# A two-layer encoder trunk: both layers in one block of all engines, a Strassen difference built from one sequence, and two orders moved in the attention

**Profile.** The page is one execution under the profiler, slowest core; times in us unless marked ns, Lnnn a source line. Parts: engine busy times, 40 slices in busy tenths (PEclk is TensorE's granted clock), DMA queues, the critical chain, the costliest instruction groups (busy, mean ns, idle before and its releaser), DMA issues. The chain is left out here.

```text
span 2374.4 us, 37592 instructions
## 1 busy us (share of the span) xinstructions
PE 2298.0 (97%) x14600; PEld 2096.6 (88%) x14600; DVE 1255.8 (53%) x2026; ACT 897.5 (38%) x1891; POOL 1241.2 (52%) x1029
## 2 busy tenths in 40 slices
PE   7999989999999999999998998999999999999998
PEld 7999878998999999999997878888778888888886
DVE  5221467459444444444457468855854444444444
ACT  5125666444222222222234446654532222222222
POOL 1344387545555555555533347764555555555551
PEclk9999999999999999999999999999999999999999
DMA  5131002422111111111112000023211111111111
GB/s 205 46 115 55 22 19 76 138 85 58 54 50 54 45 50 54 54 54 50 51 41 69 18 3 1 2 81 94 72 49 54 54 53 45 54 54 49 54 54 75
DMA packets 186352, 137.25 MB, mean 58 GB/s; under 512 B 7233, under 2 KB 176082, under 8 KB 186178
## 3 DMA queue, kind: packets, MB, share of 16 engines
q1 hardware_dynamic: 186048, 134.77, 18.3%
q10 hardware_dynamic: 130, 0.09, 0.0%
HBM read 121.69 MB, written 12.85 MB: 57 GB/s over the span
## 5 line engine op out<-in xcount | busy, mean ns | idle before, releaser
L2286 POOL TENSOR_TENSOR w_lo<-stage,w_hi 128x512 fp32r<-128x512 f32 x374 | 505.7, 1356 | 617.4 <-ACT w_hi L2282 615.2
L2282 ACT ACTIVATE w_hi<-stage 128x512 fp32r<-128x512 f32 x374 | 233.3, 629 | 564.8 <-PE PS L173 564.5
L2652 DVE TENSOR_TENSOR hT<-hT,PS 128x528 f32<-128x528 f32 (+1 forms) x384 | 266.9, 696 | 311.8 <-PE PS L173 311.3
L171 PE MATMUL PS<-x_hi,w_lo 128*128 128x264 f32 (+2 forms) x1092 | 353.0, 323 | 10.3 <-DVE x_lo L568 5.1
L171 PE MATMUL PS<-s_hi,w_lo 128*128 128x264 f32 (+1 forms) x1104 | 353.4, 320 | 4.1 <-DVE s_lo L2604 3.1
L173 PE MATMUL PS<-s_hi,w_hi 128*128 128x264 f32 (+1 forms) x1104 | 353.8, 320 | 0.0
L172 PE MATMUL PS<-s_lo,w_hi 128*128 128x264 f32 (+1 forms) x1104 | 352.7, 319 | 0.0
L172 PE MATMUL PS<-x_lo,w_hi 128*128 128x264 f32 (+2 forms) x1092 | 351.2, 322 | 0.0
L173 PE MATMUL PS<-x_hi,w_hi 128*128 128x264 f32 (+2 forms) x1092 | 351.0, 321 | 0.0
L171 PE MATMUL PS<-b_hi,w_lo 128*128 128x264 f32 (+1 forms) x864 | 279.3, 323 | 4.3 <-DVE a L2662 4.3
L172 PE MATMUL PS<-b_lo,w_hi 128*128 128x264 f32 (+1 forms) x864 | 278.8, 323 | 0.0
(11 more groups left out here) (351 smaller groups left out, 4932.8 us busy)
## 6 DMA issues: line engine op xcount, KB each, us to landing
stage<-in_ffn_w SPq DMA_DIRECT2D x280, 256.0 KB, 2.8
stage<-in_even_w_out SPq DMA_DIRECT2D x32, 256.0 KB, 2.7
stage<-in_odd_w_out SPq DMA_DIRECT2D x32, 256.0 KB, 2.7
stage<-in_mla_w_in SPq DMA_DIRECT2D x12, 512.0 KB, 6.4
stage<-in_gqa_w_qkv SPq DMA_DIRECT2D x12, 512.0 KB, 3.8
h_spill<-hT SPq DMA_DIRECT2D x8, 528.0 KB, 5.1
hT<-h_spill SPq DMA_DIRECT2D x8, 528.0 KB, 6.6
conv_hi<-s_hi SPq DMA_DIRECT2D x4, 528.0 KB, 2.7
```

The costliest lines, as they stand in the source:

```text
L171: T.matmul(out, a_lo, b_hi, start=first, stop=False)
L2282: A.activation(ring(w_hi, n), source(n), ACT.Copy).then_inc(rounded, 1)
L2286: G.tensor_tensor(ring(w_lo, n), source(n), ring(w_hi, n).bitcast(F32), ALU.subtract).then_inc(split, 1)
L2652: V.tensor_tensor(o, o, sums(st.slot), ALU.add).then_inc(drained, 1)
```

**Old kernel.**

- time, median of 3: 2378.43 us (2377.09 to 2380.94)
- the profiled execution: 2376.18 us, its span 2374.4 us
- TensorE matmuls (PE) busy: 2298.0 us, 97%
- VectorE (DVE) busy: 1255.8 us, 53%
- GpSimd (POOL) busy: 1241.2 us, 52%
- ScalarE (ACT) busy: 897.5 us, 38%
- granted TensorE clock over the span: 0.993 of full speed
- DMA: 137.25 MB, mean 58 GB/s

**Computes.**

```python
def swiglu(h, w1, w3, w2):
    return (jax.nn.silu(h @ w1) * (h @ w3)) @ w2

def trunk(x, meta_tokens, ...):
    h = jnp.concatenate([meta, x], axis=1)
    for l in range(DEPTH):                     # DEPTH = 2
        hn = rms_norm(h, mix_norm_g[l])
        if l % 2 == 0:
            h = h + mla_conv_mixer(hn, ...)    # 4 heads of 192, values 128
        else:
            h = h + gqa_axial_mixer(hn, ...)   # 8 query heads, 2 key heads of 128
        h = h + swiglu(rms_norm(h, ffn_norm_g[l]), ffn_w1[l], ffn_w3[l], ffn_w2[l])
    return h[:, N_META:]
```

**Patch.** The number of products and matmuls stays the same. Six things move:

- The two layers' blocks become one, and the block that cleared the semaphores between them is gone. GpSimd clears those of the latent part one by one during layer 0's tail, and they are used again. Where the block's end ordered the engines, single waits stand now: `wait_products`, `wait_chunk`, `wait_squares`, `wait_bank`.
- The mean of squares of the second sequence (`norm.average(1)`) is taken behind the first product of layer 1 and not ahead of it, and VectorE's `find_rstd` moves behind three additions.
- In the Strassen part the columns are swapped, so that one of the four differences (`make_d`, product 4) needs the first sequence alone. Its four quarters are built and split at steps 30 and 33; `make_t` and `split_t` keep three of four.
- Of a weight unit's blocks, the last two (a22 and S4) change places.
- For one of a unit's two groups of query tiles (`after_finish`), chunk 0 of `output` goes with the other three chunks.
- In layer 1, GpSimd's staging of keys and of queries is cut into two parts each, spread over tiles 1 to 3; before, both stood whole at tile 1.

```diff
--- before.py
+++ after.py
@@ -111,21 +111,12 @@
             return nc.alloc_sbuf_tensor_at(name, shape, dt, offset=places[base] + 4 * at)
-        in_use = []
+        in_use, recycled = [], []
         def sem(name):
-            in_use.append(nc.alloc_semaphore(name=name))
+            in_use.append(recycled.pop() if recycled else nc.alloc_semaphore(name=name))
             return in_use[-1]
-        def clear_semaphores():
-            with nc.Block() as block:
-                @block.gpsimd
-                def _(pool):
-                    nc.clear_and_free_semaphores(list(in_use))
-            in_use.clear()
         x_hi = sb("x_hi", [P, KC, TOKENS], F32R)
@@ -1230,8 +1223,10 @@
             def scalar(act, then):
+                steps.wait_products(act)
                 round_piece(act, 3)
                 for c in range(KC):
+                    steps.wait_chunk(act, c)
                     if c >= 3:
@@ -1273,14 +1268,19 @@
             def tensor(pe, then):
-                norm.average(1)
                 for n, (b, i) in enumerate(work):
                     t0 = token_column(i)
+                    if n == 1:
+                        steps.wait_squares(pe)
+                        steps.wait_bank(pe, 7)
+                        norm.average(1)
                     block_ = sum(n >= e for e in ends)
                         pe.wait_ge(copied, earlier[-1] + 1)
-                    elif banks[n] == 7:
+                    else:
+                        steps.wait_bank(pe, banks[n])
+                    if banks[n] == 7 and not earlier:
                         pe.wait_ge(norm.rstd_ready, 2)
@@ -1315,8 +1315,9 @@
             def vector(dve, link, then):
-                norm.find_rstd(dve, link, 1)
                 for c in range(1, KC):
+                    if c == 4:
+                        norm.find_rstd(dve, link, 1)
                     dve.wait_ge(norm.squared, c + 1)
@@ -1564,6 +1564,10 @@
                 return q_tiles[js[0]][0], sum(q_tiles[j][1] for j in js)
+            def after_finish(n):
+                return group_of[tiles[n][1]] == (1 if L0 else 0)
             def out_columns(n):
@@ -1707,13 +1711,14 @@
                     return staged[:, :, NOPE:NOPE + 2 * ROPE].rearrange("p j (w n) -> p j w n", w=2)
-                def stage_keys(u):
+                def stage_keys(u, parts=(0, 1)):
                     s, hd = units[u]
                         i0 = tiles_from(s)
-                        first_steps.wait_keys(pool, u)
-                        if keys_before[u]:
+                        if 0 in parts:
+                            first_steps.wait_keys(pool, u)
+                        if keys_before[u] and 0 in parts:
                             pool.wait_ge(turned, all_prepared(u - 1))
@@ -1727,14 +1732,19 @@
                         else:
-                            G.tensor_tensor(k_stage[:, :, :], k_tok1[:, i0:i0 + TILES, kh * HD:(kh + 1) * HD],
-                                            rn.broadcast_to([P, TILES, HD]), ALU.mult).then_inc(staged_k, 1)
-                def stage_queries(u):
+                            for part in parts:
+                                at = (slice(0, 3), slice(3, TILES))[part]
+                                staged = G.tensor_tensor(k_stage[:, at, :], k_tok1[:, i0:i0 + TILES, kh * HD:(kh + 1) * HD][:, at, :],
+                                                         rn[:, at, :].broadcast_to([P, (3, 2)[part], HD]), ALU.mult)
+                            if 1 in parts:
+                                staged.then_inc(staged_k, 1)
+                def stage_queries(u, parts=(0, 1)):
                     s, hd = units[u]
-                    if u:
+                    if u and 0 in parts:
                         pool.wait_ge(turned, all_prepared(u - 1))
-                    first_steps.wait_queries(pool, u)
+                    if 0 in parts:
+                        first_steps.wait_queries(pool, u)
                     n = TILES if L0 else MAIN
@@ -1744,12 +1754,16 @@
                         rn = rn_q1[:, b, s * MAIN:(s + 1) * MAIN, at:at + 1]
-                    staged = G.tensor_tensor(q_stage[:, 0:n, 0:P], src[:, :, 0:P], rn.broadcast_to([P, n, P]), ALU.mult)
                     if L0:
-                        staged = G.tensor_tensor(twice(q_stage),
-                                                 src[:, :, NOPE:QK].unsqueeze(2).broadcast_to([P, n, 2, ROPE]),
-                                                 rn.unsqueeze(3).broadcast_to([P, n, 2, ROPE]), ALU.mult)
-                    staged.then_inc(staged_q, 1)
+                        G.tensor_tensor(q_stage[:, 0:n, 0:P], src[:, :, 0:P], rn.broadcast_to([P, n, P]), ALU.mult)
+                        G.tensor_tensor(twice(q_stage), src[:, :, NOPE:QK].unsqueeze(2).broadcast_to([P, n, 2, ROPE]),
+                                        rn.unsqueeze(3).broadcast_to([P, n, 2, ROPE]), ALU.mult).then_inc(staged_q, 1)
+                    else:
+                        for part in parts:
+                            at = slice(2 * part, 2 * part + 2)
+                            staged = G.tensor_tensor(q_stage[:, at, 0:P], src[:, at, 0:P], rn[:, at, :].broadcast_to([P, 2, P]), ALU.mult)
+                        if 1 in parts:
+                            staged.then_inc(staged_q, 1)
                 def stage_heads(u):
@@ -1793,10 +1807,14 @@
                     first_steps.gpsimd_at(pool, n)
-                    if j == (2 if L0 else 1) and u + 2 < len(units):
+                    if L0 and j == 2 and u + 2 < len(units):
                         stage_keys(u + 2)
-                    if j == (3 if L0 else 1) and u + 2 < len(units):
+                    if L0 and j == 3 and u + 2 < len(units):
                         stage_queries(u + 2)
+                    if not L0 and j in (1, 2) and u + 2 < len(units):
+                        stage_keys(u + 2, (j - 1,))
+                    if not L0 and j in (2, 3) and u + 2 < len(units):
+                        stage_queries(u + 2, (j - 2,))
                     if j == len(q_tiles) - 1 and u + 1 < len(units):
@@ -1984,11 +2002,11 @@
                     m = n - lag - 1
-                    if 0 <= m < len(tiles) and closes_group(m):
+                    if 0 <= m < len(tiles) and closes_group(m) and not after_finish(m):
                         output(m, [0])
                     if 0 <= m < len(tiles) and closes_group(m):
-                        output(m, [1, 2, 3])
+                        output(m, [0, 1, 2, 3] if after_finish(m) else [1, 2, 3])
                     then(pe, n)
@@ -2106,7 +2124,7 @@
                     unit = 2 * (p - 1) + w
-                    parts = (("raw", a11), ("S2", unit), ("raw", a12), ("S1", unit), ("S3", unit), ("S4", unit), ("raw", a22))
+                    parts = (("raw", a11), ("S2", unit), ("raw", a12), ("S1", unit), ("S3", unit), ("raw", a22), ("S4", unit))
                     for place, i in enumerate(FIRST_ORDER if unit == 0 else range(7)):
@@ -2167,20 +2186,32 @@
             def bh(kb, s, k):
-                m = s_hi[:, 0:4 * LEN].rearrange("p (k t) -> p k t", k=4) if (kb, s) == (0, 1) else b_hi[:, kb + s, :, :]
+                m = b_hi[:, 2 * kb + s - 1, :, :] if kb or s else s_hi[:, 0:4 * LEN].rearrange("p (k t) -> p k t", k=4)
                 return m[:, k, 0:nn]
             def bl(kb, s, k):
-                m = s_lo[:, 0:4 * LEN].rearrange("p (k t) -> p k t", k=4) if (kb, s) == (0, 1) else b_lo[:, kb + s, :, :]
+                m = b_lo[:, 2 * kb + s - 1, :, :] if kb or s else s_lo[:, 0:4 * LEN].rearrange("p (k t) -> p k t", k=4)
                 return m[:, k, 0:nn]
+            def d_part(j, part):
+                return x_lo[:, 2 * j + part, 0:nn]
+            def d_raw(j):
+                return lo_raw[:, 2 * j + 1, 0:nn]
+            t_homes = [[(x_lo, 0, 1), (x_lo, 1, 1), (x_lo, 2, 1), (x_lo, 3, 1), (x_lo, 4, 1), (x_lo, 5, 1)],
+                       [(x_lo, 6, 1), (x_lo, 7, 1), (x_hi, 0, 0), (x_hi, 0, 1), (x_hi, 4, 0), (x_hi, 4, 1)],
+                       [(x_hi, 1, 0), (x_hi, 1, 1), (x_hi, 5, 0), (x_hi, 5, 1), (x_hi, 2, 0), (x_hi, 2, 1)],
+                       [(x_hi, 6, 0), (x_hi, 6, 1), (x_hi, 3, 0), (x_hi, 3, 1), (x_hi, 7, 0), (x_hi, 7, 1)]]
             def t_part(i, j, part):
-                if j < 2:
-                    at = j * 4 * TOKENS + i * TOKENS + part * LEN
-                    return x_lo[:, :, :].rearrange("p c t -> p (c t)")[:, at:at + nn]
-                at = (j - 2) * 2 * TOKENS + (i // 2) * 4 * TOKENS + (i % 2) * TOKENS + part * LEN
-                return x_hi[:, :, :].rearrange("p c t -> p (c t)")[:, at:at + nn]
+                buffer, c, s = t_homes[j][2 * i + part]
+                return buffer[:, c, s * LEN:s * LEN + nn]
+            def t_count(j, i):
+                return 4 + 3 * j + i + 1
             def u_part(m, u, s):
@@ -2208,14 +2239,16 @@
                     return u_part(k, s_hi, st.s), u_part(k, s_lo, st.s)
```

(166 more changed lines are left out.)

**Forecast.** TensorE sets the time with unchanged matmuls, so only its standstill and low clock can be won. Seam 8, Strassen sums 12 and layer 1's attention 4 make 24 us, less 2 for other waits: 2356 us, range 2348 to 2368.

**Effect.** Run time went down by 0.76%.

| | before | after |
|---|---|---|
| time, median | 2378.3 us (2377.09 to 2380.94) | 2360.94 us (2358.24 to 2361.97) |
| ratio | | 0.9924, 95% interval 0.9907 to 0.9941 |
| span of the profiled execution | 2374.4 us | 2356.5 us |
| PE busy | 2298.0 us | 2290.3 us |
| PE without a matmul | 76.4 us | 66.2 us |

The kernel is 17.4 us faster. Of the span's 17.9 us, 10.2 are less standstill of TensorE and 7.7 less busy time for the same 14600 matmuls. The lesser busy time is mostly the clock: between 300 and 2300 us it was low, at half of full speed, for 20.5 us in the trace before (in five places) and for 6.8 us in the trace after (in two), and half of the difference is 6.8 us.

A forecast was written before the change was run, and what follows sets the result against it.

The forecast's parts named there:

- The seam: Between layer 0's last product and layer 1's start: of 5.57 us standstill and up to 3.5 us clock loss, 8 us back.
- The Strassen sums: Around the first Strassen products of both layers: eight VectorE passes leave each jam for steps without TensorE waits, 12 us gained.
- first case against itself: Strassen part of both layers: moved sums delay the second sequence's rows, 6 us per layer; slower overall had chance 0.04.
- The attention of layer 1: Layer 1's attention loop: later value chunks and shorter staging free part of 8.9 us of waits, 4 us gained.
- the 2 us taken off: No place named: 2 us subtracted from the 24 us sum for what turns into other waits.
- second case against itself: Attention of both layers: late value chunk leaves TensorE idle 0.7 us in each of 24 units, 18 us; slower overall 0.04.

**Why the prediction was right in its sum and wrong in one term.**

The forecast was 2356 us (2348 to 2368); measured were 2360.94 us. The main cause of the 17.4 us is that TensorE stands still less at the seam and around the first Strassen products of both layers, where it waited for VectorE, and in layer 1's attention, and that its clock stays up. In the traces, TensorE is without a matmul for 66.2 us and not 76.4, and between 300 and 2300 us at half its clock for 6.8 us and not 20.5, which is worth up to 6.8 us more. The matmuls are the same.

The seam. The forecast gave it 8 us: 5.57 us of standstill until the block's end and up to 3.5 us lost to the clock, less short waits for VectorE's passes. Between layer 0's last product and the first evacuated query tile of layer 1 the traces show 7.2 us less, and with the seam alone put back to two blocks and the old order this stretch was 8.3 us longer, at 2369.3 us. This term was right, and so was the mechanism: the first product now follows VectorE's passes chunk by chunk. The forecast did not say which edit gives it, and the runs do: neither alone gives much. One block with the mean of squares still ahead of the first product took 2369.3 us: TensorE waits 5.0 us for VectorE's last drain, nearly as long as it had waited for the block's end (5.57 us), and then works at half its clock until 1270.3 us. Two blocks with the mean behind the first product took 2366.7 us: the wait for the block's end is still 5.72 us. At the seam the single block alone is worth 0.4 us, the later mean alone 1.8 us, and both together 8.3 us. The 1.8 us go with the clock, which was back up at 1263.8 us there and at 1271.2 us with neither edit; what decides when it comes back is not shown. The single block alone is worth so little for two reasons. VectorE's last pass ended at 1260.6 us before and the block at 1262.1, so only 1.5 us of the wait were the block's end alone. And once the block's end is gone, GpSimd begins a weight split of layer 1 at 1258.3 us, beside which one of VectorE's last passes takes 2.24 and not 0.76 us, and the 1.5 us are spent again. With both edits the first product asks for one chunk of the input at a time and starts at 1254.24 us, right behind the last product of layer 0.

The clock is a part of it. It fell to 0.50 of full speed, the lower of TensorE's two levels, 1.2 of 2.4 GHz, 2.4 to 4.2 us after TensorE had stopped, in each of the four traces with a standstill of 5.0 to 5.7 us; after the change it is 1.00 over the whole seam. It stayed low until 3.5 to 8.2 us after TensorE had begun again, and this, not the standstill, makes most of the difference between the four. The Trainium skill, page "TensorE: Matmul & The Clock Gate", section "Wait — 56ns, not 53.3ns?", states that matmuls of 512 columns follow each other at 426.7 ns at the low clock and 215.7 ns at the high one; the traces agree, with 0.42 to 0.43 us behind the standstill and 0.22 us in the kernel after (1254.24 to 1254.46 us).

The Strassen sums. The forecast gave 12 us, 6 us for eight of VectorE's passes taken out of the jam in each layer (the stretch in which TensorE waits and VectorE is nearly full), and said that they go to where TensorE has no waits. This is the step that failed. Measured were 3.6 + 3.5 = 7.1 us between the two traces, and 7.5 us with the part alone undone (2367.0 us); up to 1.5 us of either depend on a low clock in layer 0 that the trace after does not have and three others with the same Strassen part do. The place was not free: five of the eight passes, 4.4 us of VectorE, now stand ahead of VectorE's copy of a row of the second sequence from PSUM, for which it waits only 2.36 us when they are left out. The row is copied 2.2 us later with them, and what follows it in the jam is late too. With the eight passes left out altogether, and ScalarE's four with them, the two stages were 1.7 + 1.4 = 3.1 us shorter, at 2355.2 us. 7.5 + 3.1 = 10.6 us is near the 12 of the forecast: the size of what was taken out was about right, the price of putting it elsewhere was missing, and 1.4 us more did not come. Of the 3.42 us that TensorE still stands still in layer 0, 1.3 us go with the moved passes; 2.1 us stay without them. The forecast had this delay of the second sequence's row as its first case against itself, at 6 us per layer; it came, at 1.7 and 1.4 us. The exchange of two weight blocks went in with this part and was not tried alone.

The attention of layer 1. The forecast gave 4 us; the traces show 5.2 us. With the early value chunk back in both layers layer 1's attention was 3.5 us longer; with GpSimd's staging whole again it was 1.4 us longer. Together 4.9 us, so the late chunk is the larger share: its 5.2 us of waits for VectorE's part of the probabilities are gone, and 5.8 us came back with the early chunk. The other half of the reasoning was weaker. Of the 3.7 us of waits for GpSimd that the forecast counted here, 2.3 lie in layer 0, where the staging did not change. In layer 1 the waits for GpSimd's probabilities, in three buffers together, did not fall but rose, from 2.7 to 4.1 us; with the staging whole they would have been 5.1 us.

The attention of layer 0. The forecast gave it no number of its own and took 2 us off the sum for waits that appear elsewhere. The late chunk is used there too, and it costs 2.0 us: with the early chunk layer 0's attention took 134.3 us, as before the change, and 136.3 us with the late one. In layer 0 the chunk filled a time in which VectorE emptied the bank of the transposed probabilities; without it there the transposes waited 3.1 us longer in all. That this is as much as the 2 us taken off is chance, since the forecast named no such place. Of the forecast's second case against itself, that a late chunk leaves TensorE idle in every unit, this much is true, in one layer, and 2 us and not 18.

The sum: -2.0 + 3.6 + 7.8 + 5.2 + 3.5 = 18.1 us, against 17.9 us of the spans and the 22 of the forecast. The late chunk as a whole is worth 1.5 us by the stages. By time alone it is not shown: the ratio to before was 0.9933 without it and 0.9924 with it, with intervals that overlap. Layer 0's attention with the late chunk took from 135.8 to 138.0 us over the kernels, and the clock orders them: it was low for 3.4 us in those with 136.2 to 136.4 us, for 6.8 us in those with 138.0, and never in that with 135.8. With the early chunk it took 134.3 us in both traces that have it, with the clock low for 3.4 us.

**What to carry to other kernels.**

A barrier that ends last is not yet what costs: ask what the engine would wait for if it were gone, and what other engines would start once it is. Here the barrier and the order of the first piece of work behind it had to change together. Work moved off a jammed engine has a price where it lands, and the length of that engine's wait at the new place (here 2.36 us for 4.4 us of passes) says what is free. Work that waits can still be the filler for a longer wait, so the same move can give in one layer and cost in the next: book it by stage, not by the total.

**What the runs showed of the hardware.**

VectorE's passes with both inputs in SBUF take more than twice as long while GpSimd reads SBUF. In the kernel after, in the jam of layer 0 (start, duration):

```profile
569.77 1.65 POOL L2453 TENSOR_TENSOR c<-c,stage 128x512 f32<-128x512 f32 x1
570.29 1.69 DVE L2637 TENSOR_TENSOR t<-x_raw,t 128x528 f32<-128x528 f32 x1
...
580.60 0.71 DVE L2637 TENSOR_TENSOR t<-x_raw,t 128x528 f32<-128x528 f32 x1
```

The same operation took 1.69 us beside a GpSimd operation and 0.71 us at 580.60 us, when GpSimd had none; GpSimd's own takes 1.65 us there and 1.27 us at its shortest in this stretch. The drains `hT<-hT,PS`, with one input in PSUM, never took over 0.706 us in 384 passes. The Trainium skill, page "SBUF — State Buffer", section "Who interferes with whom", states that a VectorE instruction with two SBUF inputs contends with a GpSimd instruction that reads SBUF, and one with at most one SBUF input does not (outside its two-port modes); both halves agree with these rows. At the seam it is the same: a pass that splits `x_lo` takes 0.76 us alone and 2.24 us beside GpSimd's weight split (1258.30 us, 2.51 us) in the kernel with one block and the mean still first, and so VectorE's backlog there, for which TensorE waited, is partly GpSimd's. How much of the jams would go without GpSimd's work was not tried.
